# Block 1's experts chosen in four parts, with a list of its own for the order of work

**Profiler page.** One profiled execution on the slowest core, in us unless ns is written; L12 is line 12 of the kernel. 1 busy time (PEld: TensorE's weight loads), 2 busy tenths in 40 slices (PEclk: granted clock), 3 DMA queues, 4 the chain that ended last, 5 costly groups with the idle time before them and its releaser, 6 DMA issues.

```text
span 1761.8 us, 15683 instructions
## 1 busy us (share of the span) xinstructions
PE 1357.6 (77%) x4836; PEld 799.5 (45%) x4836; DVE 1317.5 (75%) x3054; ACT 389.7 (22%) x899; POOL 598.0 (34%) x518
## 2 busy tenths in 40 slices
PE   8998889997997873698868775888687766656564
PEld 7875676664664651344456332443464321111121
DVE  2514288888587779879776987788768979888887
ACT  0133022212332111355111222552112220000000
POOL 0000024434233222435323452444324445543440
PEclk9999999998999887899989896999798887886868
DMA  7645379999799978899999999999999999999995
GB/s 279 239 143 213 137 282 421 421 370 406 313 361 405 413 309 322 349 420 377 417 416 420 421 422 401 411 380 420 418 418 421 421 422 421 421 421 422 421 422 232
DMA packets 98980, 649.66 MB, mean 369 GB/s; under 512 B 10448, under 2 KB 11984, under 8 KB 23248
## 3 DMA queue, kind: packets, MB, share of 16 engines
q0 software_dynamic: 73728, 536.90, 74.2%
q1 hardware_dynamic: 25168, 111.76, 16.1%
HBM read 646.52 MB, written 2.10 MB: 368 GB/s over the span
## 4 chain that ended last, share of the span: by engine, by line
PE 38%; DVE 30%; DMA 25%; issue 3%; ACT 3%; POOL 1%; DVEq 0%; SPq 0%; POOLq 0%; ACTq 0%
PE psum L1462 13%; DMA ring<-in_uv,idx 13%; DVE ring L996 11%; PE psum L1259 8%; DMA proj<-in_w_chunks 6%; PE psum L1244 4%; DVE y_dve L1018 3%; PE psum L1423 3%; DMA proj<-in_uv,idx 3%; DMA wbuf<-in_w_chunks 3%; PE psum L1321 2%; DVE proj L996 2%; PE psum L1402 2%; PE psum L1390 2%; PE psum L1350 1%
## 5 line engine op out<-in xcount | busy, mean ns | idle before, releaser
L684 POOL DMA_INDIRECT ring<-in_uv,idx x440 | 511.7, 1163 | 1036.9 <-PE psum L1462 646.1
L1462 PE MATMUL psum<-ring,proj 128*128 128x512 f32 x1104 | 598.1, 689 | 236.3 <-DVE proj L1013 144.2
L996 DVE CUSTOM_DVE_ANT_0 ring<-ring,h 128x1024 f32<-128x1024 f32 x440 | 523.6, 1223 | 71.5 <-DMA ring<-in_uv,idx 67.8
L1462 PEld LDWEIGHTS psum<-ring,proj 128*128 128x128 f32 x1104 | 227.7, 217 | 559.9 <-issue 237.1
L1186 ACT ACTIVATE gelu<-dots 128x2 f32<-128x2 f32 x256 | 51.2, 203 | 816.4 <-DVE dots L996 815.7
L1018 DVE SCALAR_TENSOR_TENSOR y_dve<-ring,wts,y_dve 128x1024 f32<-128x1024 f32 x164 | 210.1, 1281 | 2.0
L1462 PE MATMUL psum<-proj 128*128 128x512 f32 x184 | 104.3, 697 | 35.2 <-DVE proj L1013 35.2
L684 POOL DMA_INDIRECT proj<-in_uv,idx x72 | 85.9, 1193 | 90.0 <-PE psum L1462 72.2
L817 DVE TENSOR_REDUCE negmax<-psum 128x1 f32<-128x512 f32 x64 | 42.8, 688 | 94.8 <-PE psum L1321 94.4
L996 DVE CUSTOM_DVE_ANT_0 proj<-proj,h 128x1024 f32<-128x1024 f32 x72 | 88.1, 1223 | 25.7 <-DMA proj<-in_uv,idx 25.1
L1259 PE MATMUL psum<-wbuf,proj 128*128 128x256 f32 x432 | 98.7, 382 | 0.7 <-ACT work L1173 0.7
(11 more groups left out here) (177 smaller groups left out, 1456.7 us busy)
## 6 DMA issues: line engine op xcount, KB each, us to landing
wbuf<-in_w_chunks SPq DMA_DIRECT2D x28, 1024.0 KB, 22.7
proj<-in_w_chunks SPq DMA_DIRECT2D x26, 1024.0 KB, 20.0
ring<-in_w_in SPq DMA_DIRECT2D x17, 1024.0 KB, 9.7
ring<-in_w_chunks SPq DMA_DIRECT2D x10, 1024.0 KB, 5.1
wbuf<-in_w_in SPq DMA_DIRECT2D x9, 1024.0 KB, 8.7
ring<-in_uv,idx POOLq DMA_INDIRECT x440, 15.1
work<-in_w_chunks SPq DMA_DIRECT2D x16, 256.0 KB, 16.4
proj<-in_w_in SPq DMA_DIRECT2D x3, 1024.0 KB, 12.7
```

What stands on the lines that cost most here:

```text
L684: nc.gpsimd.indirect_dma_start(out=slot(n), out_offset=None, in_=uv_d, in_offset=bass.IndirectOffsetOnAxis(ap=idx[c % 2][:, i:i + 1], axis ...
L996: ins = v.tensor_tensor_reduce(out=u, in0=u, in1=h[B // BATCHES % 2][:], scale=1.0, scalar=0.0, op0=ALU.mult, op1=ALU.add, accum_out=dots[ ...
L1462: ins = t_.matmul(bank[j][:], diag_of(n), slot(n)[:, D + j * 512:D + (j + 1) * 512], start=False, stop=False, skip_group_check=True)
```

**Starting point.**

| | before |
|---|---|
| time, median of 3 runs (lowest to highest) | 1763.29 us (1758.58 to 1763.61) |
| profiled execution: its own time, its span | 1763.61 us, 1761.8 us |
| VectorE busy | 1317.5 us (75%) |
| TensorE busy, matmul | 1357.6 us (77%) |
| GpSimd busy | 598.0 us (34%) |
| DMA | 649.66 MB, mean 369 GB/s |
| of it gathers (software_dynamic queue) | 536.90 MB, 74.2% of the engines' span |
| the chain that ended last | PE 38%, DVE 30%, DMA 25% |

**Reference program.**

```python
# x: 512 tokens x 1024; attention, gates and a LayerNorm give h; then, for every token:
q = (h @ w_query).reshape(T, 8, 2, 128)                  # 8 heads, 2 halves
s = einsum('thid,hind->thin', q, sub_keys)               # scores of 128 keys per half
sv, si = top_k(s, 16)
cand = (sv[:, :, 0, :, None] + sv[:, :, 1, None, :]).reshape(T, 8, 256)
cv, ci = top_k(cand, 16)
experts = si[0][ci // 16] * 128 + si[1][ci % 16]         # 16 experts per head, 128 per token
gates = softmax(cv)
u, v = u_table[experts], v_table[experts]                # 16384 rows of 1024 each
w = gelu(einsum('td,thkd->thk', h, u)) * gates
y = einsum('thk,thkd->td', w, v)
out = layer_norm(ALPHA * h + y)
```

**Modification.** Block 1 gets a list of its own, SECOND_ORDER, with 18 groups, and is routed in four parts of two heads, as block 0 is. In the new list no group stands between `query1` and `chooseC0`. A group `G2` stands between `subln` and `y_tiles`, which block 1 did not use before; after `keys0` four groups follow (G1, G0, G0, G0), where there were five (G2, G2, G1, G0, G0). The digits of some dots-only names differ, which has no effect. VectorE's steps that are counted for block 1 go from 210 to 254. Blocks 2 and 3 keep their order.

```diff
-DVE_STEPS = 210
-FIRST_DVE_STEPS = 254
+DVE_STEPS = {2: 210, 4: 254}
...
-USED = "-xxxx-xxxxxx--x-xxxxx---x---x---"
...
+SECOND_ORDER = [
+        "D3", "q_tiles", "S3", "G3", "q_copy", "attend0", "late_tile0", "attend1", "late_tile1", "late_copy0", "G1",
...
+        "attend11", "late_tile11", "late_copy10", "S2", "attend12", "late_copy11", "D2", "attend13", "sigmoid", "S2",
+        "attend14", "subln", "G2", "y_tiles", "y_copy", "branches", "G3", "merge", "m_tiles", "m_copy", "outproj",
+        "ln1_rows", "G3", "ln1", "h_tiles", "h_copy", "query0", "G3", "qq_copy0", "keys0", "query1", "s_copy0",
+        "top0", "qq_copy1", "keys1", "cand0", "best0", "query2", "s_copy1", "chooseA0", "exp0", "chooseB0",
+        "chooseC0", "G1", "qq_copy2", "keys2", "top1", "query3", "s_copy2", "qq_copy3", "keys3", "s_copy3", "cand1",
+        "best1", "G0", "chooseA1", "exp1", "chooseB1", "chooseC1", "top2", "G0", "cand2", "best2", "chooseA2",
+        "exp2", "chooseB2", "chooseC2", "G0", "top3", "cand3", "best3", "chooseA3", "exp3", "chooseB3", "chooseC3",
+        "ln2_rows"]
...
         def heads_of(b, n):
-            return (2 * n, 2) if b == 0 else (4 * n, 4)
+            return (2 * n, 2) if b < 2 else (4 * n, 4)

         def parts(b):
-            return 4 if b == 0 else 2
+            return 4 if b < 2 else 2
...
-        def in_order(stage, dots_of, sums_of, b, done=0):
+        def in_order(stage, dots_of, sums_of, b):
...
+            for name in SECOND_ORDER if b == 1 else ORDER:
```

More of the change, by code:

```diff
@@ L70, with batches @@
 W_BUFS = 4
-DVE_STEPS = 210
-FIRST_DVE_STEPS = 254
+DVE_STEPS = {2: 210, 4: 254}
 FIN_STEPS = 5
 A_STEPS = UNITS + 3
-ORDER = ["G2", "rope", "D2", "q_tiles", "S2", "G3", "q_copy", "attend0", "late_tile0", "attend1", "late_tile1",
[6 rows of a table removed]
-         "branches", "G3", "G2", "merge", "m_tiles", "m_copy", "outproj", "ln1_rows", "G3", "ln1", "h_tiles",
[5 rows of a table removed]
-USED = "-xxxx-xxxxxx--x-xxxxx---x---x---"
+ORDER = [
[3 rows of a table added]
+        "attend14", "subln", "G2", "y_tiles", "y_copy", "branches", "G3", "G2", "merge", "m_tiles", "m_copy",
[5 rows of a table added]
+SECOND_ORDER = [
[6 rows of a table added]
+        "attend14", "subln", "G2", "y_tiles", "y_copy", "branches", "G3", "merge", "m_tiles", "m_copy", "outproj",
[6 rows of a table added]
 BATCHES = SLOTS // BATCH
-def is_batch(name):
-    return name[0] in "GD"
-assert sum(is_batch(name) for name in ORDER) * 2 == BATCHES == 2 * len(USED)
+def batches(order):
+    return 2 * sum(name[0] in "EGD" for name in order)
 FIRST_ORDER = (["rope", "q_tiles", "q_copy"]
@@ L126 @@
                   "early_copy23"])
-DONE = 2 * sum(name[0] == "E" for name in FIRST_ORDER)
+DONE = batches(FIRST_ORDER)
+assert batches(ORDER) == BATCHES == DONE + batches(SECOND_ORDER), (batches(ORDER), BATCHES, DONE, batches(SECOND_ORDER))
 LATE_PIECES = 8
 LOOP_CH = LATE_PIECES
-ATTENTION_PLACES, FIRST_TAKE = 13, (1, 2, 3, 3)
 LAST_BY_DVE = 2
@@ L405, in alone @@
                 self.wait()
-        def in_order(stage, dots_of, sums_of, b, done=0):
[L410 to L415, removed]
+        def in_order(stage, dots_of, sums_of, b):
+            n = (b - 1) * BATCHES + (DONE if b == 1 else 0)
+            for name in SECOND_ORDER if b == 1 else ORDER:
                 kind, by_dve = name[0], name[1:]
@@ L418, in in_order @@
                     stage(name, b)
-                    continue
-                place += kind != "S"
-                if done and USED[place] == "-":
                     continue
@@ L427, in in_order @@
                 if kind != "D":
-                    take = FIRST_TAKE[int(by_dve)] if done and place < ATTENTION_PLACES else int(by_dve)
                     for half in range(2):
-                        sums_of(n - 2 + half, take)
+                        sums_of(n - 2 + half, int(by_dve))
             assert n == b * BATCHES, n
@@ L489, in build @@
         for b in range(1, NB):
-            in_order(lambda name, b: None, lambda B: None, count, b, DONE if b == 1 else 0)
+            in_order(lambda name, b: None, lambda B: None, count, b)
         for B in range((NB - 1) * BATCHES, NB * BATCHES):
@@ L499, in build @@
             in_order(lambda name, b: joins.update({taken[-1] + 1 + RING + b - 1: b}) if name == "merge" else None,
-                     lambda B: taken.extend(gathers_of(B)), lambda B, by_dve: None, b,
-                     DONE if b == 1 else 0)
+                     lambda B: taken.extend(gathers_of(B)), lambda B, by_dve: None, b)
         free = collections.deque(range(RING))
@@ L843, in stages @@
                 if name == "rope":
-                    hold["steps"] = Steps(dve, dve_step, FIRST_DVE_STEPS + (b - 1) * DVE_STEPS if b else 0)
+                    hold["steps"] = Steps(dve, dve_step, sum(DVE_STEPS[parts(c)] for c in range(b)))
                 steps = hold["steps"]
@@ L988, in choose @@
                 if n == parts(b) - 1:
-                    assert steps.n == (DVE_STEPS if b else FIRST_DVE_STEPS), steps.n
+                    assert steps.n == DVE_STEPS[parts(b)], steps.n
             def dots_of(B):
@@ L1055, in _, with round_ @@
             first_block(stages, batch)
-            def round_(b, done):
-                in_order(stages, dots_of, sums_of, b, done)
+            def round_(b):
+                in_order(stages, dots_of, sums_of, b)
                 finish(b - 1, add_up(b - 1))
-            round_(1, DONE)
-            for b in range(2, NB):
-                round_(b, 0)
+            for b in range(1, NB):
+                round_(b)
             for B in range((NB - 1) * BATCHES, NB * BATCHES):
@@ L1217, in _ @@
             first_block(stages, batch)
-            in_order(stages, dots_of, sums_of, 1, DONE)
+            in_order(stages, dots_of, sums_of, 1)
             begin_y(1)
```

**Predicted.** While block 1 is routed, the DMA engines and then VectorE were taken to limit the kernel. 6 us added and 7 to 14 saved gave 1 to 8 us less, taken as 5: 1758 us, range 1748 to 1770.

**Effect.** The kernel now needs 0.61% more time.

The changed kernel takes 1773.6 us (median of 5 runs, 1773.43 to 1777.9) against 1763.07 us before (5 runs, 1758.58 to 1763.61): ratio 1.0061, 95% interval 1.0049 to 1.0074. It is slower by 0.6%, and lies above the predicted range; slower had been given a chance of 0.18. The profiled execution took 1773.43 us, its span is 1771.6 us, 9.8 longer than before. In both kernels 649.66 MB are moved and from 760 us on the DMA engines are full, so the loss arises earlier.

A forecast was written before the change was run, and what follows sets the result against it.

The forecast's parts named there:

- slower: Whole kernel: the case that the change makes it slower, chance 0.18, beside faster by over 0.3% 0.45 and within 0.37.
- VectorE's 44 more steps: VectorE, block 1's routing: 254 steps for 210, at some 0.15 us each, add 6 us.
- waits for landing gathers: VectorE, block 1's routing: these waits, 3.5 us in one row and some 7 in all, are saved.
- into idle time: VectorE, before the branches: one group moved there saves up to 7 us, unless its gathers have not landed.
- strongest way to the other side: Moved group waits for gathers in full DMA queues; first keys 8 us later, nothing saved, 44 steps with new holes: 1769 us.
- Earlier indices: Block 1's routing: first indices near 622 to 632 us instead of 664.8, as two heads' indices come before the rest is scored.
- GpSimd's 27.5 us of waiting for them: GpSimd, after block 0's last gather: the 27.5 us wait for block 1's first indices goes, but is not all gained.
- the one hole became several: DMA engines, block 1's routing: with slots still full, the one hole becomes several small ones.
- every 13 to 16: Block 1's gathers: each group feeds the DMA engines some 10 us and comes only every 13 to 16 us.

**Why the prediction missed.**

The forecast was 5 us less, from three terms: 6 us added by VectorE's 44 more steps, 7 us saved in waits for landing gathers, and up to 7 us saved by doing one group of four gathers (their dots and sums) earlier, "into idle time". Measured: 10.5 us more (ratio 1.0061, interval 1.0049 to 1.0074).

**The main cause, which the prediction had as a gain: the group moved ahead of the transposes of y.** It stands between the last product of subln (the normalization that closes the attention) on VectorE and the transposes of its result y on TensorE. VectorE is busy with the group for 8 us, TensorE waits 7.6 us for its diagonals and then needs 5.9 us for its sums, and the branch products, the output projection and LayerNorm 1 hang on the transposes. These start 12.6 us later (1.9 of it lie ahead of all that was changed), and from subln's last product to LayerNorm 1's last operation it takes 53.5 us instead of 43.4. With this move alone, the routing left in two parts, the kernel took 1772.76 us beside 1763.27 (ratio 1.0049, interval 1.0032 to 1.0065), nearly the whole loss; with the group put back and the four parts kept it took 1767.09 us (1.0013, interval 1.0001 to 1.0025). A part of the delay is made good further on: the first query product starts 7.6 us later, as the 6.0 us for which it had waited for its weights are gone, and the search of the first key scores 5.5 us later.

**The idle time that the prediction counted on does not lie there.** VectorE's idle time in this stretch (8.8 us in one piece) lies behind the branch products, where it waits for the last one, and that one waits for its weights. VectorE's timeline has the wait before

```profile
563.63 0.69 DVE L894 TENSOR_TENSOR work<-proj,psum 128x512 f32<-128x512 f32 x1 [8.83 <-PE psum L1390]
```

and in the changed kernel

```profile
575.64 0.69 DVE L894 TENSOR_TENSOR work<-proj,psum 128x512 f32<-128x512 f32 x1 [8.33 <-PE psum L1389]
```

The load of these weights stands in its queue behind a load of x that waits for the transposes of y, so the wait moves with them and absorbs nothing. The queue's timeline has the weights' load at 543.22 us before,

```profile
543.22 0.46 SPq L604 DMA_DIRECT2D proj<-in_w_chunks  x1
```

and at 555.72 us in the changed kernel,

```profile
555.72 0.43 SPq L604 DMA_DIRECT2D proj<-in_w_chunks  x1
```

and TensorE's wait for it is 4.4 us before and 3.9 after. (The order of the loads in this queue was left as it is in all runs, so what another order would give isn't known.) Nor was the idle piece itself free. With the group put there, behind the branch products, the kernel took 1766.43 us in two parts (1.0019, interval 1.0008 to 1.0031) and 1774.24 in four (1.0054, interval 1.0037 to 1.0070): the DMA engines are full, and the group's own last dot and two dots of the next group waited for gathers that had not landed, 12.5 us in all with four parts. That was the prediction's own strongest way to the other side; for the changed kernel it named first keys 8 us later and a time of 1769 us. They came 5.5 us later and the time was 1773.6 us, and the cause named was not the one at work there: the moved group's own gathers had landed, and what delayed the chain was its work.

**The old place was nearly an idle one.** Before, this group ran while VectorE would otherwise have waited for the first key scores (transposes of h, query weights, query and key products). From the start of LayerNorm 1's last operation to the search of the first key scores it takes 16.2 to 17.6 us in the five profiles without the group in that place, 16.6 in the changed kernel, of which 6.2 are waiting. It takes 18.5 us in two of the three profiles with it, so its 8 us of work cost there 1 to 2 us. In the third, that of the kernel before, it takes 23.1 us, with a wait of 4.5 for GELU in the group. Taking the group away therefore saves little: with four parts, the stretch from LayerNorm 1's last operation to the clearing of block 0's sums takes 108.7 us with the group there and 105.7 without (with two parts 107.4, that wait among them, and 100.9). Put behind the last choice instead, with nothing ahead of y, the group made the kernel take 1772.06 us beside 1764.56 (1.0038, interval 1.0024 to 1.0051).

**The saved waits were replaced.** The waits for landing gathers did vanish, 6.7 us, as forecast. But between LayerNorm 1's end and the clearing of block 0's sums VectorE waited 13.6 us in all in the changed kernel, and 12.8 before. The two long ones in the changed kernel (what waits, what for, the sum in us, how often, the longest):

```profile
DVE sv L798 <- ACT work L1172: 6.2, 1, 6.2
DVE wts L1005 <- ACT gelu L1185: 6.0, 4, 5.1
...
```

This term of the sum, some 7 us saved, measured 0.8 us lost.

**The 44 steps cost more than forecast, and a lighter list hid it.** From LayerNorm 1's last operation to the clearing of block 0's sums, less VectorE's waits, it is 92.1 us in the changed kernel and 86.3 in the kernel with the group moved and two parts: 5.8 us more, beside a forecast of 6. But the agreement is luck. The digit of a group is the number of its four sums that VectorE makes, and the new list has lighter digits: of the old G2, G2, G1, G0, G0 one G2 was moved, and G1, G0, G0, G0 are left, so the other G2 has become a G0. In this stretch VectorE's sums are, in the changed kernel,

```profile
L1018 DVE SCALAR_TENSOR_TENSOR y_dve<-ring,wts,y_dve 128x1024 f32<-128x1024 f32 x4 | 5.1, 1284 | 0.1
```

and in the kernel with the group moved and two parts

```profile
L1017 DVE SCALAR_TENSOR_TENSOR y_dve<-ring,wts,y_dve 128x1024 f32<-128x1024 f32 x6 | 7.7, 1281 | 0.1
```

With the diagonals, VectorE's work on groups is 32.2 us for 35.3, 3.1 less; all its other operations are 65.4 us for 56.6, so the 44 steps cost 8.8 us (0.20 each, where 0.15 were taken). TensorE makes two sums more for it. No run changes the digits alone.

Halved widths don't halve durations. In the kernel before, one of the small steps of the choice and the comparison with the table take

```profile
657.18 0.22 DVE L969 TENSOR_TENSOR work<-work 128x64 f32<-128x64 f32 x1
...
657.69 1.23 DVE L974 TENSOR_TENSOR work<-work,iota 128x1024 bf16<-128x1024 f32 x1
```

and at half the width, in the changed kernel,

```profile
623.00 0.18 DVE L969 TENSOR_TENSOR work<-work 128x32 f32<-128x32 f32 x1
...
623.45 0.69 DVE L974 TENSOR_TENSOR work<-work,iota 128x512 bf16<-128x512 f32 x1
```

The wide one falls to 56%, the small one only to 82%. The Trainium skill's page "VectorE: DVE Perf Modes", section "The TRN2 errata — SBUF-src ops pay a fixed extra latency per instruction", says just this, that an operation pays a fixed amount whatever its size, and many small tiles pay it each time; by that rule, the trace agrees.

**Earlier indices were worth nothing, as the forecast had it, which gave them no term.** The first indices stood 37 us earlier, within the range that was forecast for them, and GpSimd's 27.5 us of waiting for them went. But its next waits are for slots (23.2, 10.3, 12.4, 20.1 us), as VectorE consumes a group only between two choices: the one hole became several. The groups' gathers were issued every 15 to 28 us, not every 13 to 16, and there were four groups between the choices, not three. With the group in its old place and four parts the DMA share from 600 to 760 us is 0.84, and 0.85 before.

The sum as it should have been, in the profiles: 10.1 for the group ahead of y, less 8.2 of its work later, plus 8.8 for the steps, less 3.1 for the lighter list, plus 0.8 of waits, less 0.5 at the end, is 7.9 us; with 1.9 us that lie ahead of all that the change touches it makes the 9.8 of the spans. The step that failed is "one group moves to before the branches, into idle time": it was counted as 7 us saved and nothing lost, and it cost 10.1 before it saved 8.2.

Open: how much the emptied old place costs in the changed kernel by itself. With the group behind the last choice, the stretch behind LayerNorm 1 is 6.2 us longer, but 3.6 of it are a wait for TensorE's sums that the new place brings. The run in which the old place stays filled, a group stands ahead of y and the last G0 is left out for it (1770.77 us beside 1764.56, 1.0033, interval 1.0020 to 1.0045) came out between the expectations.

**What to carry to other kernels.**

An engine's idle time is free only for work that stands behind what the other engines wait for. Ask of an idle piece what ends it: if that event is itself started by something that the inserted work delays (here a weight load that follows on the transposes), the idle piece moves along and absorbs nothing; and if the buffers fill at full DMA rate, consuming one group earlier makes it and the next ones wait to land. Before work is taken out of a place, see what its engine would wait for without it: a row with no idle time may be the filling of a wait. And when a list of work is rewritten, count what each of its entries costs on each engine: here a lighter digit hid a third of the cost of the new steps.

**What the runs showed of the hardware.**

The seven other profiles reach subln's last product 1.9 to 4.3 us later than that of the kernel before, though the order of work up to there is the same in all. It is mostly the granted clock of TensorE. After a stretch in which it was nearly idle, the four score products and the sixteen products of a late tile (a piece of a projection, computed between the steps of the attention) took, in the kernel before,

```profile
427.54 2.30 PE L1321 MATMUL psum<-kT,work 64*128 64x512 f32 x4
429.77 3.72 PE L1259 MATMUL psum<-wbuf,proj 128*128 128x256 f32 x16
```

and with the group behind the last choice (the same order up to here)

```profile
425.94 3.78 PE L1319 MATMUL psum<-kT,work 64*128 64x512 f32 x4
429.65 6.07 PE L1257 MATMUL psum<-wbuf,proj 128*128 128x256 f32 x16
```

The windows show the clock from 427 to 432 us: before

```profile
427.00:432.00 5.00, 5.00 (x15) 2.88 (x15) 3.62 (x6) 1.56 (x4) 2.96 (x3) 0.88 1.01 426
```

and in that run

```profile
427.00:432.00 5.00, 5.00 (x10) 2.53 (x9) 2.93 (x5) 1.56 (x4) 4.09 (x4) 0.50 1.01 426
```

that is, at 0.50 (1.2 GHz) throughout, where the kernel before was back at full clock (2.4 GHz) for most of it. In all seven it was 0.50 in this window, and in all seven the way from the four products ahead of these (423.83 us before, 422.23 in that run) to VectorE's first division in the softmax behind them (446.05 and 448.28) is 3.8 to 4.2 us longer. Whether chance or something in the programs makes it so isn't shown; so 2 to 4 us of any difference between two such profiles may be of this kind, which is as much as the four parts, or the group behind the branch products, cost (medians 3.8 and 3.2 us apart from the kernel before). The Trainium skill's page "TensorE: Matmul & The Clock Gate", section "What's actually happening", calls the point at which the clock rises run-variable; these two rows of one order of work agree.

The same thing made the moved group dearer than its work: in the changed kernel its eight products of 512 columns took 5.9 us behind 7.6 us of idle time, at a granted clock of 0.62, and the eight of the group ahead of it 3.6 us, at 1.00. By these rows an estimate of 2.3 us of the 10.1 is the clock.
